# A two-layer hybrid encoder on one core: bank claims, a weight split and two norms reordered in the feed-forward stage

## What was changed

Three orders change; no work is added or removed. In the first feed-forward group TensorE claims the gate's and the up product's bank of a tile together, ahead of the tile's first product. The split of the panel released by `fgu` 1 (panel 66) moves, on ScalarE and VectorE, ahead of the activation of the `fgu` product. At the end of layer 0 the split of the next layer's panel 0 moves, on both engines, ahead of the norm of tile 0.

```diff
@@ tile_pass (TensorE)
                     for i, (name, j0, dst) in enumerate(parts):
-                        if dst is None:
-                            dst = claim(l, name, j0 + t)[:, :]
@@ first feed-forward group (TensorE)
                 for t in range(NT):
                     pe.wait_ge(*xa_done.at(l, 6 + 2 * t))
-                    tile_pass(t, [("fg", 0, None), ("fu", 0, None)], xn_hi, xn_lo,
+                    dsts = [claim(l, name, t)[:, :] for name in ("fg", "fu")]
+                    tile_pass(t, [("fg", 0, dsts[0]), ("fu", 0, dsts[1])], xn_hi, xn_lo,
                               (lambda: turn_x(l, 4, "h", 1)) if t == 0 else None)
@@ ScalarE
-                    if (name != "wo" or j < 2) and (name, j) != ("fgu", 1):
+                    if name != "wo" or j < 2:
                         panels_hi(n)
...
                 silu_tanh(GROUPS, 0)
                 silu_tanh(GROUPS, 1)
-                panels_hi(AT["fgu", 1])
                 f_hi_part(GROUPS)
...
                 if not last_layer:
+                    next_hi(0)
                     act.wait_ge(*x_done.at(l, 3))
                     norm(6, 0, xres[:, 0, :])
-                    next_hi(0)
                     next_hi(1)
@@ VectorE
-                    if (name != "wo" or j < 2) and (name, j) != ("fgu", 1):
+                    if name != "wo" or j < 2:
                         panels_lo(n)
...
                 for t in range(NT):
                     silu(GROUPS, t)
                     f_product(GROUPS, t)
-                panels_lo(AT["fgu", 1])
                 f_lo_part(GROUPS)
...
                 if not last_layer:
+                    split_lo(l + 1, 0)
                     normed(l + 1, 0, rstd_done.at(l, 6), 0, 1)
-                    split_lo(l + 1, 0)
                     xa_lo(l + 1, 0, "xn", 0)
```

## The program it belongs to

```python
for l in range(2):
    xn = rmsnorm(x, pre_mix_g[l])
    proj = xn @ w_in[l]                      # recurrent branch, attention, gates: not touched
    ...
    x = x + rmsnorm(mixed, post_mix_g[l])
    h = rmsnorm(x, pre_ffn_g[l])
    f = (silu(h @ w_ffn_gate[l]) * (h @ w_ffn_up[l])) @ w_ffn_down[l]   # 1024 -> 2816 -> 1024
    x = x + rmsnorm(f, post_ffn_g[l])
```

## Where the time went without the edit

| what the page and the trace show | before |
|---|---|
| time of the profiled execution, its span | 823.39 us, 821.6 us |
| TensorE busy, share of the span; granted clock | 808.5 us, 98%; 9 tenths or more in all 40 slices |
| chain that ended last, share of TensorE | 97% |
| VectorE, ScalarE busy | 537.7 us (65%), 419.5 us (51%) |
| all that TensorE waited for, by the list of waits | five lines: 2.8, 2.2, 1.0, 0.8, 0.5 us |
| high part of a panel (L946, ScalarE), mean | 1915 ns |
| low part of a panel (L1302, VectorE), mean | 2290 ns |
| layer 0: first closing panel of tile 1 multiplied (its last product starts at 405.52, 0.39 long) | 405.91 us |
| layer 0: square for the next layer's norm of tile 0 starts on ScalarE (L951) | 407.01 us |

### Profiler output for the unedited kernel

The page is one execution under the profiler, slowest core; times in us unless marked ns, Lnnn a source line. Parts: engine busy times, 40 slices in busy tenths (PEclk is TensorE's granted clock), DMA queues, the critical chain, the costliest instruction groups (busy, mean ns, idle before and its releaser), DMA issues.

```text
span 821.6 us, 10326 instructions
## 1 busy us (share of the span) xinstructions
PE 808.5 (98%) x4221; PEld 683.9 (83%) x4221; DVE 537.7 (65%) x549; ACT 419.5 (51%) x543; POOL 69.2 (8%) x131
## 2 busy tenths in 40 slices
PE   7999999999999999999999999999999999999997
PEld 4898898888888888888879989988888888888885
DVE  5798898556666464545488869975467645645652
ACT  5556878633455343434345588865336434443431
POOL 7331000000120000000011300000003100000000
PEclk9999999999999999999999999999999999999999
DMA  9875545354358566654448735444454466655511
GB/s 280 262 256 157 160 162 184 119 184 164 108 200 279 175 213 204 198 164 151 154 132 274 276 131 186 155 154 154 158 199 153 169 218 208 201 179 187 198 52 51
DMA packets 80016, 148.07 MB, mean 180 GB/s; under 512 B 7137, under 2 KB 27745, under 8 KB 79970
## 3 DMA queue, kind: packets, MB, share of 16 engines
q1 hardware_dynamic: 79552, 147.40, 54.3%
q10 hardware_dynamic: 418, 0.02, 0.0%
HBM read 146.36 MB, written 1.05 MB: 179 GB/s over the span
## 4 chain that ended last, share of the span: by engine, by line
PE 97%; DVE 1%; DMA 1%; issue 0%; ACT 0%; POOL 0%; SPq 0%; DVEq 0%; POOLq 0%; ACTq 0%
PE work L636 17%; PE work L638 17%; PE work L637 17%; PE acc L636 9%; PE acc L638 9%; PE acc L637 9%; PE work L628 4%; PE work L630 4%; PE work L629 4%; PE work L770 1%; PE acc L701 1%; PE work L724 1%; DMA weights_raw<-in_w_in 1%; PE acc L714 1%; PE work L733 1%; PE work L734 1%
## 5 line engine op out<-in xcount | busy, mean ns | idle before, releaser
L1302 DVE TENSOR_TENSOR weights_lo<-weights_raw,weights_hi 128x2048 fp32r<-128x2048 f32 x132 | 301.7, 2290 | 156.1 <-ACT weights_hi L946 156.1
L946 ACT ACTIVATE weights_hi<-weights_raw 128x2048 fp32r<-128x2048 f32 x132 | 252.5, 1915 | 210.9 <-PE work L638 118.8
L636 PE MATMUL work<-weights_hi,act_a_hi 128*128 128x512 f32 x544 | 214.4, 394 | 0.0
L638 PE MATMUL work<-weights_hi,act_a_lo 128*128 128x512 f32 x544 | 212.1, 390 | 0.0
L637 PE MATMUL work<-weights_lo,act_a_hi 128*128 128x512 f32 x544 | 211.9, 389 | 0.0
L638 PEld LDWEIGHTS work<-weights_hi,act_a_lo 128*128 128x128 f32 x544 | 102.1, 188 | 21.4
L636 PEld LDWEIGHTS work<-weights_hi,act_a_hi 128*128 128x128 f32 x544 | 102.2, 188 | 21.0
L637 PEld LDWEIGHTS work<-weights_lo,act_a_hi 128*128 128x128 f32 x544 | 102.2, 188 | 20.5
L636 PE MATMUL acc<-weights_hi,act_b_hi 128*128 128x512 f32 x240 | 94.3, 393 | 0.0
L638 PE MATMUL acc<-weights_hi,act_b_lo 128*128 128x512 f32 x240 | 93.5, 390 | 0.0
L637 PE MATMUL acc<-weights_lo,act_b_hi 128*128 128x512 f32 x240 | 93.4, 389 | 0.0
(11 more groups left out here) (182 smaller groups left out, 895.9 us busy)
## 6 DMA issues: line engine op xcount, KB each, us to landing
weights_raw<-in_w_in SPq DMA_DIRECT2D x43, 1024.0 KB, 5.3
weights_raw<-in_w_ffn_down SPq DMA_DIRECT2D x22, 1024.0 KB, 4.9
weights_raw<-in_w_ffn_gate SPq DMA_DIRECT2D x20, 1024.0 KB, 5.2
weights_raw<-in_w_ffn_up SPq DMA_DIRECT2D x20, 1024.0 KB, 5.1
weights_raw<-in_w_pa SPq DMA_DIRECT2D x8, 1024.0 KB, 5.0
weights_raw<-in_w_pb SPq DMA_DIRECT2D x8, 1024.0 KB, 5.0
weights_raw<-in_w_o SPq DMA_DIRECT2D x8, 1024.0 KB, 4.8
weights_raw<-in_w_ffn_gate SPq DMA_DIRECT2D x4, 512.0 KB, 4.0
```

Of the source, the lines that this page charges most:

```text
L636: mm(dst, xh, wh, start=first, stop=False)
L638: return mm(dst, xl, wh, start=False, stop=final)
L946: activate(w_hi[:, SLOT[n], :], raw[:, n % RAW, :], ACT.Copy).then_inc(hi_done.sem, 1)
L1302: v.tensor_tensor(w_lo[:, SLOT[n], :], raw[:, n % RAW, :], bits(w_hi[:, SLOT[n], :]), ALU.subtract).then_inc(split_done.sem, 1)
```

## Forecast, written ahead of the run

The prediction took TensorE, busy for 98% of the span, to set the time. Its terms, 2.2 (claims) + 1.2 (panel 66 split) + 0.2 (norm) = 3.6 us, gave 827.0 us, range 825.4 to 828.2.

## Measured

Run time went up by 0.57%.

The changed kernel takes 828.36 us (median of 6 runs, 827.75 to 828.88) against 823.38 us (823.04 to 824.38): 4.98 us more, a ratio of 1.0057 with a 95% interval of 1.0046 to 1.0068. That is slower by 0.6%, clear of the spread of the runs, 0.16 us above the forecast range (825.4 to 828.2) and 1.4 us above the forecast of 827.0.

The account below looks back on a forecast made before the run.

Parts of the forecast that it names:

- That the moves could remove nothing and that each wait counts in full: TensorE, whole kernel: none of its few waits lies at the three changed places, so any new wait adds in full.
- The claims: Tile 1's gate product: TensorE waits for VectorE's tile 0 product, then restarts with exposed weight load; 1.1 us per layer, 2.2 in all.
- The split of panel 66: Last fgu columns: activations end near 397.87, TensorE wants the turn at 397.09; some 0.6 us remain per layer, 1.2 in all.
- The next layer's norm: Step to the next layer: VectorE's low split ends near 410.1, norm near 411.4, turn stands at 411.19; about 0.2 us, once.
- The other side, not slower at 824.8 us: Claim costs only the instruction's overhang, some 0.7 per layer, and later panels' slack absorbs the late turn; within 0.2%, chance 0.08.

## Review

### Why the prediction was right in direction and in two terms, and wrong in the third

The main cause of the 4.98 us (823.38 to 828.36) is that a bank of PSUM is claimed too early. A claim makes TensorE wait until the last reader of the bank is done. TensorE, 98% busy, now asks for tile 1's up bank ahead of tile 1's gate product, when VectorE is still working on tile 0's product of gate and up. With the claims alone put back the kernel took 825.69 us, 2.67 us less. The other two moves cost 1.35 us (827.01 with the split of panel 66 alone put back behind the activation of the last columns) and 1.13 us (824.45 against 823.32 with the third move alone, the split of the next layer's panel 0 ahead of the norm, on the kernel before).

- **That the moves could remove nothing and that each wait counts in full: right for the sum, not for the reading of the waits.** The three parts add up to 5.15 of 4.98, and no wait was taken up behind. The prediction said that none of TensorE's waits lay at the three places. Two of them lie close behind the third and hang on the same work of VectorE, the low parts of the next layer's panels: 0.54 at 420.95 and 0.26 at 425.15 in the trace of the kernel before. They stayed as they were in the changed kernel (0.55 and 0.30), so the sum was not hurt. They do matter for a repair: with VectorE's subtract alone put back behind the norm, the first grew to 0.95 and 0.40 of the 1.07 gained was lost again (827.71 us).
- **The claims, forecast as a wait for VectorE's product of tile 0 plus a restart, 1.1 us in each layer, 2.2 in all: right mechanism, slightly short.** Tile 1's first product started 1.31 behind its predecessor instead of 0.23, 1.08 late. The next activation on ScalarE, at 245.88 before and 246.82 after, moved by 0.94, while the one ahead of the wait had come 0.27 earlier (238.28 and 238.01): 1.21 in all, and 1.21 in layer 1 too. The 0.13 above the 1.08 comes behind the restart: the first product after the wait is followed after 0.31, not 0.23, and the next ones 0.23 to 0.24 apart. Undoing the claims gave 2.67 (2.42 by the traces).
- **The split of panel 66, forecast to make the product of the last columns late for its transposes (the turn) by 0.6 in each layer, 1.2 in all: right.** The turn took 0.58 longer in layer 0 (0.94 against 0.36 from the first transpose to the next product); putting the split back gave 1.35.
- **The next layer's norm, behind the split of that layer's panel 0, forecast 0.2: wrong in size, and here the step that failed, because a wait was missing in it.** It measured 1.13 to 1.17: 1.13 in the times, 1.17 from the trace (ScalarE's square behind the panels moved by 2.71, from 415.01 to 417.72, the square ahead of the step by 1.54, from 403.22 to 404.76). The prediction counted VectorE's order only: subtract until 410.1, norm until 411.4. It put GpSimd's part, the add and the power on one column that give the norm its reciprocal root, at nothing, as if they ran beside the subtract. The add does not: it takes 0.19 with VectorE idle, but 1.26 beside the subtract, and ends with it. With a reduction of the same length (2.29) in the subtract's place, which reads one SBUF tile and leaves out the low part of that panel, the add took 0.19 again, and TensorE's start was 0.29 late, about the forecast 0.2. A VectorE product that writes a whole tile to SBUF but takes one input from PSUM left the add at 0.19 as well (at 416.20 in the kernel before). So the forecast would have been right for an instruction with one input in SBUF; the subtract has two. The trace of the kernel before already showed it: adds of 0.89, 0.99, 1.40 and 2.25, each ending 0.05 to 0.06 behind a subtract. This is the rule of the Trainium skill, SBUF — State Buffer, section "Who interferes with whom", on VectorE instructions with two SBUF inputs; the measured numbers agree with it.
- **The other side, not slower at 824.8 us: did not happen.** It needed the late turn to be absorbed and the claim to cost 0.7 a layer; the late turn cost 1.35 us and the claims 2.67 us, 1.3 a layer.

The range ended at 828.2 and the time came to 828.36. The third term alone, at 1.13 instead of 0.2, would have moved the forecast to 827.9 and the range with it.

The traces add up a little lower than the times: twice 1.21 for the claims, 0.58 and 0.60 for the two turns and 1.17 for the norm make 4.77 us. The spans differ by 4.5 (826.1 less 821.6), because the changed kernel's trace was 0.27 earlier ahead of all three places (the same activation stands at 238.28 before and at 238.01 after). The profiled execution of the changed kernel took 828.05 us, 0.31 less than the median. Where the run-to-run spread of a few tenths comes from was not separated.

### What to carry to other kernels

Where one engine is busy for 98% of the time, read every change of order from the side of what that engine will wait for: take a buffer only ahead of its first use, and let the work that this engine needs next go before the work that it needs later (here a split that nobody waited for was put ahead of an activation and a norm that TensorE reads next). When a small GpSimd instruction stands on the path, look in the trace at its length beside long VectorE instructions with two SBUF inputs before moving one of those in front of it. And when undoing one half of a move, look one wait further: here 0.40 us of 1.07 came back as a longer wait for the next panel.

### What the runs showed of the hardware that was not expected

- GpSimd's add on 128x1 took 0.19 us alone, 0.19 beside a VectorE reduction with one SBUF input, 0.19 beside a VectorE product of a PSUM and an SBUF tile that writes to SBUF, and 1.26 beside a VectorE subtract with two SBUF inputs; it ended 0.05 behind the subtract (411.82 against 411.77). With the long add, VectorE stood idle for 0.71 between its subtract and its norm instruction.
- A wait of TensorE costs a little more than its length: a product that started 1.08 late put the work behind it 1.21 back, as the starts after it were 0.31, then 0.23 to 0.24 apart instead of 0.23.
